# Expert weights loaded by two DMA queues in turn: every second unit by GpSimd's

**Profile.** One profiled execution on the slowest core, in us unless ns is written; L12 is line 12 of the kernel. 1 busy time (PEld: TensorE's weight loads), 2 busy tenths in 40 slices (PEclk: granted clock), 3 DMA queues, 4 the chain that ended last, 5 costly groups with the idle time before them and its releaser, 6 DMA issues.

```text
span 1298.0 us, 15612 instructions
## 1 busy us (share of the span) xinstructions
PE 1231.4 (95%) x6177; PEld 867.7 (67%) x6177; DVE 751.7 (58%) x771; ACT 580.1 (45%) x533; POOL 92.4 (7%) x109
## 2 busy tenths in 40 slices
PE   7989999999989999999989999998999999999995
PEld 6977888888988746657555656665656665556562
DVE  5888644549888754654554644545645444655445
ACT  4555433444554343444543444534443544443442
POOL 1661000000660000000000000000000000000000
PEclk9999999999999999999999999999999999999998
DMA  9737655554433899999999999999999999999992
GB/s 314 271 103 244 213 187 180 186 193 145 148 116 112 325 393 416 409 409 409 409 413 412 413 414 398 415 412 410 417 409 414 403 410 412 410 415 411 403 415 109
DMA packets 118703, 425.05 MB, mean 327 GB/s; under 512 B 9008, under 2 KB 11344, under 8 KB 104288
## 3 DMA queue, kind: packets, MB, share of 16 engines
q1 hardware_dynamic: 117264, 420.21, 83.6%
q0 software_dynamic: 1216, 3.71, 1.1%
q10 hardware_dynamic: 144, 0.07, 0.0%
HBM read 422.91 MB, written 1.05 MB: 327 GB/s over the span
## 4 chain that ended last, share of the span: by engine, by line
PE 59%; DMA 17%; DVE 11%; ACT 5%; issue 4%; SPq 4%; ACTq 0%; DVEq 0%
PE bank L2176 14%; PE bank L1800 14%; PE bank L1802 13%; PE bank L1801 13%; DMA raw<-in_wd_exp 7%; DMA raw<-in_wu_exp 5%; DVE w_lo L1202 3%; SPq L663 3%; ACT w_hi L859 2%; DVE w_lo L1226 2%; DMA raw<-in_wg_exp 2%; DVE arena L1307 1%; DMA raw<-in_w_in 1%; DMA tokens<-in_wd_exp 1%; DMA arena<-in_wd_exp 1%
## 5 line engine op out<-in xcount | busy, mean ns | idle before, releaser
L1800 PE MATMUL bank<-w_hi,parts 128*128 128x512 f32 x824 | 329.8, 400 | 33.0 <-DVE w_lo L1202 26.6
L1202 DVE TENSOR_TENSOR w_lo<-raw,w_hi 128x2048 fp32r<-128x2048 f32 x114 | 259.9, 2289 | 149.1 <-ACT w_hi L859 142.4
L1802 PE MATMUL bank<-w_hi,parts 128*128 128x512 f32 x824 | 322.0, 391 | 0.0
L1801 PE MATMUL bank<-w_lo,parts 128*128 128x512 f32 x824 | 321.8, 391 | 0.0
L859 ACT CAST w_hi<-raw 128x2048 fp32r<-128x2048 f32 x114 | 216.2, 1905 | 146.6 <-DMA raw<-in_wd_exp 82.1
L1800 PEld LDWEIGHTS bank<-w_hi,parts 128*128 128x128 f32 x824 | 155.1, 188 | 94.2 <-issue 56.1
L2176 PE MATMUL bank<-raw,arena 128*64 128x512 f32 (+1 forms) x1040 | 208.0, 544 | 1.2 <-ACT arena L1095 1.2
L1802 PEld LDWEIGHTS bank<-w_hi,parts 128*128 128x128 f32 x824 | 155.0, 188 | 33.5
L1801 PEld LDWEIGHTS bank<-w_lo,parts 128*128 128x128 f32 x824 | 155.3, 189 | 29.8
L1226 DVE TENSOR_TENSOR w_lo<-raw,w_hi 128x2048 fp32r<-128x2048 f32 x60 | 138.6, 2311 | 59.7 <-PE bank L1802 45.4
L881 ACT CAST w_hi<-raw 128x2048 fp32r<-128x2048 f32 x60 | 114.0, 1909 | 75.2 <-PE bank L1802 64.1
(11 more groups left out here) (254 smaller groups left out, 1179.3 us busy)
## 6 DMA issues: line engine op xcount, KB each, us to landing
raw<-in_wu_exp SPq DMA_DIRECT2D x82, 1024.0 KB, 14.5
raw<-in_wd_exp SPq DMA_DIRECT2D x77, 1024.0 KB, 16.9
raw<-in_wg_exp SPq DMA_DIRECT2D x69, 1024.0 KB, 15.4
arena<-in_wg_exp SPq DMA_DIRECT2D x27, 1024.0 KB, 17.2
arena<-in_wu_exp SPq DMA_DIRECT2D x23, 1024.0 KB, 18.5
arena<-in_wd_exp SPq DMA_DIRECT2D x22, 1024.0 KB, 14.3
raw<-in_w_in SPq DMA_DIRECT2D x20, 1024.0 KB, 5.8
tokens<-in_wg_exp SPq DMA_DIRECT2D x16, 1024.0 KB, 17.3
```

Source lines behind the costliest of these rows:

```text
L1202: v.tensor_tensor(low(n), ring[s], high(n).bitcast(F32), ALU.subtract).then_inc(lo_ready, 1)
L1800: mm(psum, left[0], right[0], start=first, stop=False)
L1801: mm(psum, left[0], right[1], start=False, stop=False)
L1802: return mm(psum, left[1], right[0], start=False, stop=last)
```

**Starting point.**

- time, median of 3 (lowest to highest): 1299.01 us (1298.43 to 1299.57)
- profiled execution, its own time: 1299.77 us
- its span: 1298.0 us
- TensorE matmuls busy: 1231.4 us (95%)
- VectorE / ScalarE / GpSimd busy: 751.7 / 580.1 / 92.4 us
- moved by DMA: 425.05 MB, mean 327 GB/s

**Computes.**

```python
def swiglu(x, wg, wu, wd):
    return (jax.nn.silu(x @ wg) * (x @ wu)) @ wd

def moe_swiglu(x, w_router, b_router, wg, wu, wd):
    logits = (x @ w_router).astype(jnp.float32) + b_router.astype(jnp.float32)
    top_v, top_i = lax.top_k(logits, TOP_K)
    top_w = jax.nn.softmax(top_v, axis=-1)
    combine = jnp.sum(jax.nn.one_hot(top_i, N_EXPERTS, dtype=jnp.float32) * top_w[..., None], axis=-2)
    out = jnp.zeros_like(x)
    for e in range(N_EXPERTS):
        out = out + combine[..., e:e + 1] * swiglu(x, wg[e], wu[e], wd[e])
    return out

def reference(x, ...):
    for l in range(DEPTH):
        mix = hybrid_mixer(x, ...)
        h = layer_norm(ALPHA * x + mix, ln1_g[l], ln1_b[l])
        f = swiglu(h, ...) if l % 2 == 0 else moe_swiglu(h, ...)
        x = layer_norm(ALPHA * h + f, ln2_g[l], ln2_b[l])
    return x
```

**Modification.**

`later_loads` is now called by both SyncE (turn 0) and GpSimd (turn 1), for couples 1 to 3: SyncE issues the even units, GpSimd the odd ones, each in order and each after the same waits for the slot as before. GpSimd begins with it after its work of the mixers and after `order_ready`. Landings of GpSimd's loads count on semaphores of their own for each slot (`fetched_pool`). The loads of the first couple, the last four (`PAIRS`) and those of further items stay with SyncE. The loops over p were unrolled by Python in the kernel before too; the expert's number is now always read at a constant place.

```diff
+        fetched_pool = [sem(f"fetched_pool{n}") for n in range(RING)]
...
+        def pooled(p, v):
+            return 1 <= p < PAIRS and v % 2 == 1
+
+        def loads_of(s, by_pool):
+            at = [(0, v) for v in range(LATE, PAIR_UNITS)] + [(p, v) for p in range(1, PAIRS) for v in range(PAIR_UNITS)] \
+                + [(PAIRS, v) for v in range(LATE)]
+            return [(p, v) for p, v in at if SLOT[v] == s and pooled(p, v) == by_pool]
+
+        sp_loads, pool_loads = ([loads_of(s, by_pool) for s in range(RING)] for by_pool in (False, True))
+
         def landing(p, v):
-
             s = SLOT[v]
-            here = uses(s).index(v) + 1 - (1 if s < LATE else 0)
-            return fetched[s], p * (16 * len(uses(s))) + 16 * here
+            if pooled(p, v):
+                return fetched_pool[s], 16 * (pool_loads[s].index((p, v)) + 1)
+            return fetched[s], 16 * (sp_loads[s].index((p, v)) + 1)
...
+        def fetch(eng, s, src, landed_at):
+            dst = ring[s]
+            if len(src.shape) == 3:
+                dst = dst.rearrange("p (k n) -> p k n", n=src.shape[2])
+            eng.dma_start(dst, src).then_inc(landed_at[0], 16)
+
+        def slot_free(eng, p, v):
+            if is_wide(p, v):
+                eng.wait_ge(lo_ready, split_count(p, v))
+            else:
+                eng.wait_ge(unit_done, done(p, v))
+
+        def later_loads(eng, p, turn):
+            late_a, late_b, a, b = (order_at(eng, slice(p * 2 + n, p * 2 + n + 1)) for n in range(4))
+            for v, (stream, kind, blk, q) in enumerate(PAIR):
+                if v % 2 != turn:
+                    continue
+                before = [w for w in uses(SLOT[v]) if w < v]
+                slot_free(eng, *((p, before[-1]) if before else (p - 1, uses(SLOT[v])[-1])))
+                late = ROUND - LATE <= v < ROUND
+                e = (late_a if late else a) if stream == "A" else (late_b if late else b)
+                fetch(eng, SLOT[v], expert_source(kind, blk, q, e), landing(p, v))
...
-            for p in range(1, PAIRS - 1):
-                later_loads(p)
-            later_loads(PAIRS - 1, last=True)
+            for p in range(1, PAIRS):
+                later_loads(sp, p, 0)
...
+            pool.wait_ge(order_ready, 1)
+            for p in range(1, PAIRS):
+                later_loads(pool, p, 1)
```

More of the change, by code:

```diff
@@ L609, in landing_extra @@
             s = u % RING
-            return fetched[s], j * (16 * len(range(s, ITEM_UNITS, RING))) + 16 * (PAIRS * len(uses(s)) + u // RING + 1)
+            return fetched[s], j * (16 * len(range(s, ITEM_UNITS, RING))) + 16 * (len(sp_loads[s]) + u // RING + 1)
         def high(o):
@@ L620, in halves, with order_at @@
             return tuple(w.rearrange("p (k n) -> p k n", n=width) for w in (high(o), low(o)))
+        def fetch(eng, s, src, landed_at):
[18 more added lines that the diff above has]
+                fetch(eng, SLOT[v], expert_source(kind, blk, q, e), landing(p, v))
+        def order_at(eng, k):
+            return eng.value_load(order_int[0:1, k], min_val=0, max_val=E - 1)
         block = ctx.enter_context(nc.Block())
@@ L657, in _ @@
                 load(mixer_unit(1, kind, half), mixer_source(1, kind, half))
[L659 to L668, removed]
-                else:
-                    sp.wait_ge(unit_done, done(p, v))
@@ L672, in pair_loads @@
[L672 to L711, removed]
@@ L713, in _ @@
-            for p in range(1, PAIRS - 1):
-                later_loads(p)
-            later_loads(PAIRS - 1, last=True)
+            chosen_b = []
+            for v, unit in enumerate(PAIR_FIRST):
+                if unit is None:
+                    continue
+                stream, kind, b, q = unit
+                if stream == "B" and not chosen_b:
+                    sp.wait_ge(order_ready, 1)
+                    chosen_b.append(order_at(sp, slice(3, 4)))
+                before = [w for w in uses(SLOT[v]) if w < v and PAIR_FIRST[w] is not None]
+                if before:
+                    slot_free(sp, 0, before[-1])
+                elif v - LATE < RAW:
+                    sp.wait_ge(lo_ready, MOE_UNIT0 + v - LATE - RAW + 1)
+                elif SLOT[v] == 1:
+                    sp.wait_ge(ylo_ready, 4 * LAYERS)
+                elif SLOT[v] == 2:
+                    sp.wait_ge(logit_mm, 1)
+                else:
+                    sp.wait_ge(tokens_free, 1)
+                fetch(sp, SLOT[v], expert_source(kind, b, q, chosen_b[0] if stream == "B" else 0), landing(0, v))
@@ L718, in _ @@
                 if q == 0:
-                    e = order_at(slice(E + k, E + k + 1))
-                slot_free(PAIRS - 1, uses(SLOT[v])[-1])
-                fetch(SLOT[v], expert_source("d", EXP_BLOCKS - 1, q, e), landing(PAIRS, v))
+                    e = order_at(sp, slice(E + k, E + k + 1))
+                slot_free(sp, PAIRS - 1, uses(SLOT[v])[-1])
+                fetch(sp, SLOT[v], expert_source("d", EXP_BLOCKS - 1, q, e), landing(PAIRS, v))
             sp.wait_ge(table_ready, 1)
@@ L727, in _ @@
                     with sp.If(j < n_over):
-                        e = order_at(bass.ds(j + (E + 2), 1))
+                        e = order_at(sp, bass.ds(j + (E + 2), 1))
                         for u, (_, kind, b, q) in enumerate(EXTRA):
@@ L733, in _ @@
                                 sp.wait_ge(lo_ready, split_extra(j, u - RING))
-                            fetch(u % RING, expert_source(kind, b, q, e), landing_extra(j, u))
+                            fetch(sp, u % RING, expert_source(kind, b, q, e), landing_extra(j, u))
             sp.wait_ge(unit_done, n_over * ITEM_UNITS + (done(PAIRS - 1, PAIR_UNITS + LATE) + max(
```

**After the run.** Slower: a run takes 1.1% more time than it did.

| | before | after |
|---|---|---|
| median (lowest to highest) | 1299.29 us (1298.43 to 1303.75) | 1315.44 us (1314.66 to 1317.08) |
| runs | 4 | 4 |
| span of the profiled execution | 1298.0 us | 1315.4 us |

The ratio is 1.0113, with a 95% interval of 1.0096 to 1.0130: slower by 1.1%. Of 1299.29 us that is 14.7 us (12.5 to 16.9); the two medians of the table are 16.2 us apart. The text goes by 14.7.

A forecast was written before the change was run, and what follows sets the result against it. The prediction took the DMA engines to bound the kernel from the first couple of experts on: 1299 us, gain 0, plus 2 us for late last loads, gives 1301 us, 8 times in 10 between 1290 and 1326 us.

The forecast's parts named there:

- Bound by the DMA engines, and no gain from a second issuer: Couples 1 to 3: engines full at 411 GB/s, 643 us of loads, no byte removed; a second issuer gains about 0.
- neighbouring loads land together, the even one up to 2.55 us late; six loads in flight absorb this until the last ones: Split loads of couples 1 to 3, queues served in turn: lateness shows only at the last loads, charged 0 to 3 us.
- GpSimd's packets cost the engines more: GpSimd's half of couples 1 to 3: each packet 5% dearer loses 16 us, giving 1315 us; slower in all 0.42.
- The way to a faster time, gaps between packets hidden by a second queue: Loads of couples 1 to 3: 1% more rate gives 6 us, 1293 us; faster in all 0.24.

**Why the change made it slower, and what the prediction had right.**

The kernel streams expert weights in units of 1 MB through ten slots, in four couples (0 to 3) of 84 units. The change gave every second unit of couples 1 to 3 to GpSimd's DMA queue. The forecast was 1301 us, no change, in a range of 1290 to 1326 us, with "slower" the likeliest single outcome at 0.42; measured were 1315.44 us against 1299.29, 1.1% slower (0.96 to 1.30%). The range held it, the central forecast missed the loss. That the range reached so far was partly luck: it did so for a rival cause, dearer packets on GpSimd's queue, that the runs refute.

**The main cause is order.** Two queues are served packet by packet in turn, and the same kind of unit comes in packets of 2048 bytes on SyncE's queue and of 4096 on GpSimd's at the end of each couple, where the gate and up units are 512 columns wide. In 5 us there each queue had 329 packets, but GpSimd's held 1.28 MB and SyncE's 0.65 MB. So GpSimd's later units pass SyncE's earlier ones. One SyncE load took 24.2 us to land, where the same one had taken 16.3 us, and the landings that TensorE's order needs fell back by about 8 us at each of the three couples' ends (from +1.1 to +8.6, +5.8 to +13.5, +7.7 to +15.4 us). With those units read from 1024 neighbouring columns, so that all come in 4096-byte packets, the two queues cost 3.1 us over one queue with the same edit, not 14.7; with each couple's last 16 units issued by SyncE alone they cost 1.8 us (0.1 to 3.6). So 11.6 to 12.9 of the 14.7 us belong to the couples' ends. The control behind the first figure is the least certain (four runs, 1291.70 to 1299.70 us). The first of these shows the reason, the unequal packets; the second shows the place.

**Bound by the DMA engines, and no gain from a second issuer: right.** It had been argued that the engines were full, at 411 GB/s, and that SyncE's waits for slots cost nothing while some six loads are in flight. The rate within a couple stayed 412 GB/s. The Trainium skill says in DMA: Bandwidth & Descriptors, section Issuing engines are not separate DMA queues, that DMAs from SyncE and GpSimd run on the same 16 engines and that issuing from several saves only the issuing; the 412 GB/s before and after agree.

**The failed step: "neighbouring loads land together, the even one up to 2.55 us late; six loads in flight absorb this until the last ones", 0 to 3 us.** This is the term for the order, and it was mis-sized: 14.7 us were lost. That the two queues are served in turn was right, but the step took the turns to be by whole loads, or by equal shares; they are by packets, and a queue with packets of half the size gets half the bytes. It also took no account of how many loads stood queued. The lateness was about 6 us where GpSimd starts against SyncE's full queue (GpSimd's first load landed 12.4 us after issue, SyncE's, issued 0.6 us before it, 21.8) and grew by some 8 us at each couple's end. The first kind is mostly absorbed: alone, three of them cost 1.8 us. The second is not: TensorE stalls (43.34 busy us of 50 around the first such end, 47.62 before), the slots come free late, the DMA engines then find less to do (382 GB/s from 800 to 850 us, 370 from 1040 to 1080; before, 410 and 409), and a kernel that is bound by these engines can't win back bytes not moved. That part of the lag stayed: +1.1, +5.8, +7.7 us at the same place of the three couples. After such a gap TensorE also runs for a few us at the lower of its two clock levels, 1.2 GHz: its mean granted clock was 0.93 from 800 to 850 us and 0.984 to 0.986 over the four whole runs, where the 33 runs of the kernel before that were timed beside the experiments had 0.987 to 0.997. That follows from the late units and lengthens what they cost; no run separates the clock's share. It is not the main part: the kernel in which SyncE alone issued each couple's last 16 units had 0.984 to 0.993 and lost 1.8 us. The last couple's end adds its lateness in full, as no work follows in which to make it up: the weights were 8.3 us late when the last four came, but TensorE had been waiting for a unit that was 15.4 us late, and the span grew by 17.4, of which 1.0 was there before the change acts.

**The rival "GpSimd's packets cost the engines more" gave 1315 us, the measured number, for a wrong reason.** It was read from 1,216 packets, 0.188 us each, with small transfers among them. With all 256 loads, 272 MB, on GpSimd's queue the kernel took 0.9998 times the time before (0.9988 to 1.0008), at 25.0 GB/s for each engine; before, SyncE's queue had 24.2, with the small transfers of the layers before in it. Neither the queue nor GpSimd's issuing (0.53 to 0.76 us for each load) has a price here. What has one is a second queue beside it: with all of couples 1 to 3 on GpSimd's queue and the last four loads left to SyncE, these passed what GpSimd had queued, and the kernel lost 5.7 us.

**The way to a faster time, gaps between packets hidden by a second queue,** did not show: the rate with both queues at work was no higher than with one (412 GB/s from 1100 to 1200 us either way).

What stays open is why the same access becomes 2048-byte packets on one queue and 4096-byte ones on the other; that the records show it is all that is known here.

**What to carry to other kernels.**

A stream that is consumed in order and bound by DMA is best kept in one queue: here a second one added no bandwidth and gave up the order. If it must be split, count in what shares the queues are served, which is packets: compare the packet sizes of both at each stage, and look above all at where one queue starts while the other is full and where nothing follows to absorb a delay. A price guessed for an engine or a queue is best tested by moving everything there: a real price grows with what is moved, while one that came from order vanishes once nothing of the stream is left in the other queue (here 14.7 us, then 5.7 with four loads left behind, then none).

**What the runs showed of the hardware that was not expected.**

- Loads of 128 partitions x 4 rows of 512 float32 came as packets of 2048 bytes through SyncE's queue and of 4096 bytes through GpSimd's; moving 126 loads took 3072 packets off the total.
- What such loads cost goes with the rows that they read and not with the size of their packets. Alone, from 790 to 806 us, they ran at 387 GB/s in SyncE's 2048-byte packets, and at 386 in GpSimd's 4096-byte packets, with every load of couples 1 to 3 on its queue; read from rows of 1024 float32 instead of 512, in SyncE's queue, the loads of this place ran at 410. So GpSimd's larger packets win it turns beside another queue, but no bandwidth. The DMA view from 790 to 806 us, first of the kernel with every load from couple 1 on by GpSimd, then of the one with wider rows in SyncE's queue:

```profile
DMA packets 1602, 6.18 MB, mean 386 GB/s; under 512 B 96, under 2 KB 96, under 8 KB 1601
...
DMA packets 1640, 6.56 MB, mean 410 GB/s; under 512 B 101, under 2 KB 101, under 8 KB 1580
```

- Reading the last block's gate and up units from the wider rows with one queue made the kernel 0.5% faster (0.9950, 0.9930 to 0.9969). With other weights in those units it is no version of the kernel, but it prices the narrow rows.
- GpSimd's queue, with issues of 0.53 to 0.76 us, carried a stream of 410 GB/s from 604 to 1250 us, with every load of couples 1 to 3 and the four after them on it, at no cost in time (0.9998, 0.9988 to 1.0008).
